# Sums of squares in column halves, in all three updates of a two-layer hybrid trunk

### What does this kernel compute?

```python
def rmsnorm(x, g):
    y = x * lax.rsqrt(jnp.mean(x * x, axis=-1, keepdims=True) + EPS)
    return y * g

for l in range(DEPTH):
    mix = hybrid_mixer(rmsnorm(h, norm_mix_pre[l]), ...)
    h = h + rmsnorm(mix, norm_mix_post[l])
    ff = squared_relu_mlp(rmsnorm(h, norm_mlp_pre[l]), ...)
    h = h + rmsnorm(ff, norm_mlp_post[l])
```

### What does the change do?

In the three updates each square of a piece is multiplied with 64 columns of the ones and writes 64 partitions of the bank: the first square the lower half, the second the upper. When a block is complete, ScalarE copies the bank to `acc`, and a second product with all the ones (`whole_sum`) adds the two halves over the partitions; every row then counts 64 times, and the scale of the logarithm is divided by 64. The logarithms and roots of the blocks move one to three pieces later in ScalarE's order.

```diff
@@ -455,6 +455,10 @@
             m, b = piece(n)
             return dram[m:m + 2, :, t.first + b * t.bn:t.first + (b + 1) * t.bn].rearrange("k p n -> p k n")
 
+        def halves_before(l, norm, b):
+
+            return NB * (2 * l + (norm - PRE_MLP) // 2) + b
+
         def sum_bank(l, norm, b):
 
             return banks[:, 6 + sum_index(l, norm, b) % 2, 0:of_norm(l, norm).bn]
@@ -474,6 +478,7 @@
         x_hi, x_lo = sem("x_hi"), sem("x_lo")
         sq_h, sq_added, sq_read = sem("sq_h"), sem("sq_added"), sem("sq_read")
         sum_done, sum_read = sem("sum_done"), sem("sum_read")
+        halves_done, halves_copied = sem("halves_done"), sem("halves_copied")
         rs_ready = sem("rs_ready")
         banks_zeroed, branch_end = sem("banks_zeroed"), sem("branch_end")
         pad_zeroed, conv_step, xc_ready = sem("pad_zeroed"), sem("conv_step"), sem("xc_ready")
@@ -849,9 +854,16 @@
                         .then_inc(sum_done if last else sq_read, 1)
                     return
                 pe.wait_ge(sq_h, sbase + n + 1)
-                nc.tensor.matmul(sum_bank(l, norm, b), ones[:, :], sq(t, n)[:, 0, :], start=first, stop=False)
-                nc.tensor.matmul(sum_bank(l, norm, b), ones[:, :], sq(t, n)[:, 1, :], start=False, stop=last)\
-                    .then_inc(sum_done if last else sq_read, 1)
+                for half in range(2):
+                    rows = slice(64 * half, 64 * half + 64)
+                    ins = nc.tensor.matmul(sum_bank(l, norm, b)[rows], ones[:, rows], sq(t, n)[:, half, :], start=first, stop=last,
+                                           skip_group_check=True)
+                ins.then_inc(halves_done if last else sq_read, 1)
+
+            def whole_sum(l, norm, b):
+
+                pe.wait_ge(halves_copied, halves_before(l, norm, b) + 1)
+                nc.tensor.matmul(sum_bank(l, norm, b), ones[:, :], acc[:, of_norm(l, norm).cols(b)], start=True, stop=True).then_inc(sum_done, 1)
 
             def first_pair(l, norm, unit, j, slots, xbase, sbase, last_sum):
 
@@ -932,8 +944,12 @@
                         lo_pass(1, b, k)
                     if n == (2 if t is FULL else 1) and last_sum:
                         row_sum(*last_sum)
+                    if sbase > 0 and n % QT == (2 if t is FULL else 1) and n > QT:
+                        whole_sum(l, norm, n // QT - 1)
                 for k in range(QT, KT):
                     hi_passes(1, t.nb - 1, k)
+                if sbase > 0:
+                    whole_sum(l, norm, t.nb - 1)
                 for k in range(QT, KT):
                     ins = lo_pass(1, t.nb - 1, k)
                 ins.then_inc(mm_done, 1)
@@ -1403,9 +1419,15 @@
         def _(act):
             def log_mean(l, norm, b):
 
+                repeated = 64 if norm in (PRE_MLP, NEXT_PRE_MIX) or (norm == PRE_MIX and l > 0) else 1
                 act.wait_ge(sum_done, sum_index(l, norm, b) + 1)
-                nc.scalar.activation(rs[:, of_norm(l, norm).cols(b)], sum_bank(l, norm, b), ACT.Ln, scale=1.0 / D, bias=eps[:, 0:1])\
+                nc.scalar.activation(rs[:, of_norm(l, norm).cols(b)], sum_bank(l, norm, b), ACT.Ln, scale=1.0 / (D * repeated), bias=eps[:, 0:1])\
                     .then_inc(sum_read, 1)
+
+            def copy_halves(l, norm, b):
+
+                act.wait_ge(halves_done, halves_before(l, norm, b) + 1)
+                nc.scalar.activation(acc[:, of_norm(l, norm).cols(b)], sum_bank(l, norm, b), ACT.Copy).then_inc(halves_copied, 1)
 
             def inv_root(l, norm, b):
 
@@ -1426,6 +1448,8 @@
                 nc.scalar.activation(sq(t, n), Y[:, m:m + 2, t.cols(b)], ACT.Square).then_inc(sq_h, 1)
 
             def last_sum(l, norm):
+                if norm == PRE_MLP or l > 0:
+                    copy_halves(l, norm, of_norm(l, norm).nb - 1)
                 log_mean(l, norm, of_norm(l, norm).nb - 1)
                 inv_root(l, norm, of_norm(l, norm).nb - 1)
 
@@ -1530,11 +1554,12 @@
                     root(norm, 1)
                     new_piece(3)
                     new_piece(4)
-                    log_mean(l, norm + 1, 0)
+                    copy_halves(l, norm + 1, 0)
                     new_piece(5)
                     new_piece(6)
+                    log_mean(l, norm + 1, 0)
+                    new_piece(7)
                     inv_root(l, norm + 1, 0)
-                    new_piece(7)
                 else:
                     new_piece(1)
                     squares_of(2, first)
@@ -1550,13 +1575,17 @@
                     root(norm, 2)
                     new_piece(5)
                     new_piece(6)
+                    copy_halves(l, norm + 1, 0)
+                    new_piece(7)
+                    new_piece(8)
                     log_mean(l, norm + 1, 0)
-                    for n in range(7, NX - 1):
-                        new_piece(n)
+                    new_piece(9)
+                    new_piece(10)
+                    copy_halves(l, norm + 1, 1)
+                    inv_root(l, norm + 1, 0)
+                    new_piece(NX - 1)
                     log_mean(l, norm + 1, 1)
-                    inv_root(l, norm + 1, 0)
                     inv_root(l, norm + 1, 1)
-                    new_piece(NX - 1)
 
             for n in range(2):
                 m, b = piece(n)
```

### What does the profiler show before the change?

How to read it: one execution, slowest core, us unless ns; L and a number is a source line. 1 busy time by engine, 2 the same in 40 slices (tenths; PEclk the granted TensorE clock), 3 DMA queues, 4 the chain that set the end, 5 groups by cost and what they waited for, 6 DMA issues and landing times.

```text
span 2209.4 us, 34577 instructions
## 1 busy us (share of the span) xinstructions
PE 2186.9 (99%) x13888; PEld 1990.1 (90%) x13888; DVE 1640.6 (74%) x1649; ACT 899.8 (41%) x1053; POOL 342.9 (16%) x195
## 2 busy tenths in 40 slices
PE   8999999999999999999999999999999999999998
PEld 7999989999999999999989999887788888888888
DVE  7788635576878877979687886354768779779897
ACT  4564424352433433333354653242524433433435
POOL 3333215112000000000313322151130000000000
PEclk9999999999999999999999999999999999999999
DMA  4111102255653654554341111022556544643744
GB/s 145 41 54 32 37 20 96 73 180 191 252 183 138 221 187 160 194 202 172 110 142 42 53 39 39 20 96 69 179 208 231 190 182 168 237 171 127 253 152 153
DMA packets 126928, 300.49 MB, mean 136 GB/s; under 512 B 9840, under 2 KB 29552, under 8 KB 126832
## 3 DMA queue, kind: packets, MB, share of 16 engines
q1 hardware_dynamic: 59568, 172.58, 21.9%
q10 hardware_dynamic: 67264, 126.55, 16.7%
HBM read 265.24 MB, written 33.85 MB: 135 GB/s over the span
## 4 chain that ended last, share of the span: by engine, by line
PE 87%; DVE 8%; ACT 2%; issue 2%; DMA 0%; POOL 0%; SPq 0%; DVEq 0%; ACTq 0%; POOLq 0%
PE banks L808 26%; PE banks L1142 23%; PE banks L1179 22%; PE banks L978 5%; PE banks L865 3%; DVE lr L2205 1%; PE banks L870 1%; PE banks L1279 1%; PE banks L853 1%; PE banks L852 1%; PE banks L1286 1%; PE banks L1256 1%; PE banks L1235 1%; PE banks L1294 1%; DVE xc L2234 1%
## 5 line engine op out<-in xcount | busy, mean ns | idle before, releaser
L808 PE MATMUL banks<-X,w_hl 128*128 128x348 f32 (+3 forms) x3264 | 556.9, 329 | 0.0
L808 PEld LDWEIGHTS banks<-X,w_hl 128*128 128x128 f32 x3264 | 522.8, 188 | 17.1 <-issue 3.0
L1142 PE MATMUL banks<-X,w_hl 128*128 128x260 f32 (+1 forms) x2268 | 363.4, 320 | 0.0
L1142 PEld LDWEIGHTS banks<-X,w_hl 128*128 128x128 f32 x2268 | 323.9, 188 | 34.1 <-DVE Y L2468 0.4
L1179 PE MATMUL banks<-sum_hi,w_hl 128*128 128x260 f32 (+1 forms) x1440 | 310.5, 320 | 0.0
L708 POOL TENSOR_SCALAR w_hl<-w_raw 128x1024 fp32r<-128x1024 f32 x59 | 69.5, 1178 | 1155.8 <-PE banks L1142 515.7
L1179 PEld LDWEIGHTS banks<-sum_hi,w_hl 128*128 128x128 f32 x1440 | 223.6, 188 | 21.1
L1179 PE MATMUL banks<-sum_lo,w_hl 128*128 128x260 f32 (+1 forms) x720 | 191.1, 320 | 0.0
L712 POOL TENSOR_TENSOR w_hl<-w_raw,w_hl 128x1024 fp32r<-128x1024 f32 x59 | 174.6, 2959 | 4.9
L1795 ACT ACTIVATE sum_hi<-hid 128x1040 fp32r<-128x1040 f32 (+1 forms) x72 | 76.8, 1066 | 200.1 <-PE banks L1179 200.1
L2537 DVE TENSOR_TENSOR Y<-banks,Y 128x520 f32<-128x520 f32 (+1 forms) x144 | 122.5, 872 | 21.6 <-PE banks L1179 20.8
(11 more groups left out here) (271 smaller groups left out, 3706.9 us busy)
## 6 DMA issues: line engine op xcount, KB each, us to landing
w_raw<-w_units SPq DMA_DIRECT2D x142, 512.0 KB, 3.5
r<-w_units SPq DMA_DIRECT2D x88, 512.0 KB, 4.0
X<-t_mem ACTq DMA_DIRECT2D x52, 520.0 KB, 5.5
X<-t_mem ACTq DMA_DIRECT2D x52, 512.0 KB, 5.4
X<-t_mem SPq DMA_DIRECT2D x32, 520.0 KB, 5.6
X<-t_mem SPq DMA_DIRECT2D x32, 512.0 KB, 5.8
t_extra<-t_mem ACTq DMA_DIRECT2D x19, 520.0 KB, 4.4
t_extra<-t_mem ACTq DMA_DIRECT2D x19, 512.0 KB, 5.3
```

Of the source, the lines that this page charges most:

```text
L808: ins = nc.tensor.matmul(out[:, b, lead:t.width(b)], wp, xp[:, b * t.bn + lead:b * t.bn + t.width(b)], start=first and n == 0, stop=last a ...
L1142: ins = nc.tensor.matmul(banks[:, first + b, 0:t.block], wp, xp[:, b * t.block:(b + 1) * t.block], start=opens and (half, kk, i) == (0, 0, ...
```

### How long did it take before?

| | before |
|---|---|
| time, median of 3 runs | 2210.37 us (2210.19 to 2212.29) |
| the profiled execution's own time | 2211.12 us |
| its span in the trace | 2209.4 us |
| TensorE products busy | 2186.9 us (99%) |
| VectorE busy | 1640.6 us (74%) |
| ScalarE busy | 899.8 us (41%) |
| VectorE busy in 440 to 450 us | 9.63 of 10 us |
| VectorE busy in 450 to 460 us | 9.80 of 10 us |
| TensorE share of the chain that ended last | 87% |
| granted TensorE clock | 0.999 |

### Faster or slower?

Change in run time: +0.21%.

| | before | changed |
|---|---|---|
| time, median of 13 runs each | 2211.97 us (2210.19 to 2212.74) | 2216.24 us (2213.57 to 2220.14) |
| the profiled execution's own time | 2211.12 us | 2215.88 us |
| its span | 2209.4 us | 2214.2 us |
| TensorE products busy | 2186.9 us | 2184.1 us |
| ScalarE busy | 899.8 us | 903.2 us |

The ratio is 1.0021, 95% interval 1.0014 to 1.0028: slower by about 4.3 us. TensorE is busy 2.8 us less and the span is 4.8 us longer, so TensorE's idle time grew. The waits of TensorE in the changed kernel say where: engine and line, what ended the wait, us in total, times, the longest.

A forecast was written before the change was run, and what follows sets the result against it. VectorE was taken as nearly saturated before each update's last piece, so gains were counted from there: 4.2 us first update, 1.8 joint, 3.2 layer 1, together 9.2 us below 2210.37, giving 2201.2 us, range 2197 to 2207.

The forecast's parts named there:

- the forecast's terms: Ends of the three updates: last squares' sum starts 4.8, 2.5, 4.0 us earlier and takes 0.58, 0.58, 0.86 us less.
- Two half-width products run at once: Squares' sums in the updates: a piece's two halves count as one product, 0.58 us (0.86 in layer 1).
- So a piece saves 0.58 us (0.86 with 512 tokens): Squares' sums of each piece: 0.58 us instead of 1.17, in layer 1 0.86 us instead of 1.71.
- TensorE could save 5 us in an update but is held up by VectorE: Each update before its last piece: about 5 us possible on TensorE, but nearly saturated VectorE delivers pieces hardly faster.
- 4.8, 2.5 and 4.0: First update, layers' joint, layer 1: us by which the last piece's squares' sum can start earlier.
- Before the logarithm stand a copy, a product and a handoff, 1.2 us in all (1.6 in layer 1): End of each update: copy about 0.5 us, product 0.58 and handoff, 1.2 us taken off the gain, 1.6 in layer 1.
- After each update the next products wait for or just behind that root: Behind each update: the next products hang on the root, so most of the gain stays.
- VectorE's wait of 1.50 us in layer 1 goes away with a faster TensorE: Before layer 1's last rounding: the wait hangs on TensorE and should go, so rounding ends at 1565.0 instead of 1566.5.
- Slower only if the halves did not overlap, 2217 us: Rival: 64-column halves save nothing, eight products add 5 us, longer ends about 2 us, 2217 us; chance of slower 0.09.

### Why was the prediction wrong: the root came 2.7 us behind the last squares, and a piece saved 0.23 us instead of 0.58?

The main cause of the slowdown is the place of the second product of each update's last block. The squares of a piece are now summed by two products of 64 columns each (the halves), and a second product over a copy of the bank adds the two parts. For the last block that second product stands behind four and eight other passes of TensorE, so the logarithm starts 2.7 us after the last halves end (3.9 us in layer 1), where it started at once before. TensorE runs out of work behind each update and idles 1.9, 2.1 and 1.9 us, and behind one of these stretches its clock ran at 1.2 GHz long enough to lose 1.7 us in the profiled execution. With that product moved in front of the eight passes, and nothing else changed, the kernel took 2210.03 us instead of 2216.24, which turns 4.3 us slower than before into 2.1 us faster, with an interval that just reaches no change.

Between the forecast, 9.2 us faster, and the outcome, 4.3 us slower, lie 13.5 us. About 6.2 us are the place of that product with the idle time and clock behind it, 5.6 us the halves, which gained 7.8 us where the forecast's terms give 13.4, and 1.7 us the eight second products, which cost 5.7 us with the last ones well placed where 4.0 had been counted for copies, products and handoffs. By these numbers (an estimate) neither the place nor the halves would have made the kernel slower alone; together they did.

Point by point:

- *Two half-width products run at once.* Right. A piece's four instructions take 0.74 us where two full f32 products took 1.17. The forecast had read it from a small projection at the layers' joint, 24 products of 32 columns in 3.70 us, 0.62 us for each four.
- *So a piece saves 0.58 us (0.86 with 512 tokens).* Wrong in size. The halves take 0.16 us more than one full product, and the four full-width passes behind them 0.83 us instead of 0.63. The saving is 0.23 us (0.50 with 512 tokens). The projection from which the overlap was read has its 24 narrow products in a row and changes width once; here the width changes at each of 32 pieces. With the halves alone, without copy and second product, the kernel gained 7.8 us; the forecast's terms without the second product come to 13.4 us (5.4, 3.1 and 4.9).
- *TensorE could save 5 us in an update but is held up by VectorE, so the end is counted from the last piece, and the second products of the earlier blocks are not in the sum.* Wrong for the first two updates with the true saving: 12 pieces save 2.8 us and three second products take 1.74, a net of 1 us, and the chain stays on TensorE up to the last pieces there. Only in layer 1's update does it run over VectorE in the middle. Counted from an update's first piece, the sum of the last squares starts 1.4, 1.4 and 1.8 us earlier than before, not 4.8, 2.5 and 4.0. With the last product well placed, the eight products together cost 5.7 us against the halves alone.
- *Before the logarithm stand a copy, a product and a handoff, 1.2 us in all (1.6 in layer 1).* Wrong, and this is the step whose repair alone changed the sign. It priced the dependencies and left out TensorE's order: the product runs behind twelve passes of other work (0.83 + 1.26 us in the first update), so the distance was 2.7 us instead of 1.2, and 3.9 instead of 1.6 in layer 1. The copy took 0.46 us and was done 1.6 us before the product began. With the product directly behind the first four passes the gap was 1.5 us, close to what had been counted.
- *After each update the next products wait for or just behind that root.* Right, and it is what makes a late root cost time: the wait of the next tile went from none to 1.9 us.
- *VectorE's wait of 1.50 us in layer 1 goes away with a faster TensorE.* In part: it fell to 0.50 us.
- *Slower only if the halves did not overlap, 2217 us.* The time was nearly that by chance: they overlapped, and the loss came from elsewhere.
- *The clock.* It wasn't in the sum at all. The kernel before kept 2.4 GHz in all three places; that a wait of 2 us there could lower it was not considered. With the idle time filled by useless products and the root as late as before, the median fell by 1.3 us, the spread from 6.6 to 2.4 us, and no low stretch was in the trace.

What stays open: how often the clock fell in the runs that were not traced. Slower runs have lower mean clocks (0.996 to 0.999), but only one run's trace shows a drop, and the spread from 2213.6 to 2220.1 us is more than three drops of 1.7 us, one at each update, would give; so some were longer, or something else adds to it. Open too is what within TensorE makes up the 0.35 us of a change of width.

### What carries over to other kernels?

When a change puts a step before a result that others wait for, count its distance in the issue order of the engine that runs it, not only the durations it depends on: here the product's input was ready 1.6 us before it ran, and the work issued in front of it was the wait. A saving by narrower products at once has to be priced with the change of width on both sides, measured in the same alternation. Where an engine is busy 99% of the time, a new idle stretch of 2 us can cost its own length and a slower clock on top, so look at the end of the stage before the middle (here 1.9 us idle, and in one place of three 1.7 us more by the clock).

### What did the runs show of the hardware that was not expected?

- Going from products of 128 columns to two of 64 and back cost 0.35 us a pair: 0.16 us in the halves, 0.19 us in the four full-width passes behind them (348 tokens), with the full-width weights loaded 0.08 us ahead of the end of the halves instead of 0.45 us ahead of the end of a full product.
- TensorE's granted clock fell to its lower level, 1.2 GHz, behind an idle stretch of 1.90 us (preceded by continuous work), for about 3.4 us, and stayed up behind idle stretches of 2.1 and 1.9 us in the same execution. In the traces with the longest waits at these places of 0.9 us or less it did not fall. The Trainium skill, "TensorE: Matmul & The Clock Gate", section "What's actually happening", has the same two levels, set by how busy the array has lately been; the trace agrees with the levels.
